# Two transformer blocks on one core: the first norm's total and spread later among the lead products, the index weights' transposes in an attention bank, the first index scores inside the q2 product

## The chip, the cores and the metric

The kernel runs on one core of a Trainium2 chip. Its time is the device time of one launch in microseconds (us). A core has TensorE (PE in the profile: matmuls, with its weight loads as PEld), VectorE (DVE), ScalarE (ACT), GpSimd (POOL) and SyncE (SP, which issues the DMAs here). Each engine runs its own list of instructions in order; between engines, order is kept by semaphores alone.

## The reference

A first block of two hybrid layers, then a second block (feed-forward, a state-space scan, dilated attention, cross attention, feed-forward), on 512 tokens of width 1024, all float32. The change lies at the start of each of the two hybrid layers, where the norm, the input projection and the sparse attention's index scores are computed:

```python
def rms_norm(x, w):
    x32 = x.astype(jnp.float32)
    y = x32 * lax.rsqrt(jnp.mean(x32 * x32, axis=-1, keepdims=True) + NORM_EPS)
    return (y * w.astype(jnp.float32)).astype(x.dtype)

# hybrid_layer
    h = rms_norm(x, norm_w)
    p = h @ w_in
...
# dsa_attention: iq, ik are index queries and keys with a partial rotation, iw the index weights
        score = jnp.einsum('bth,bths->bts', iwb,
                           jax.nn.relu(jnp.einsum('bthd,bsd->bths', iqb, ik)))
        score = jnp.where(causal[None], score, -jnp.inf)
        _, sel = lax.top_k(score, topk)
```

4 index heads of 64 dimensions, 8 attention heads of 64; top-k is 128 keys of 512.

## The kernel before

**Layout.** Activations lie transposed: 1024 channels as 8 tiles (`KD`) of 128 partitions, 512 tokens along the free axis. Every dense product of the input projection (`idx0` to `idx3`, `q0` to `q3`, `za`, `zb` and so on) gives 128 output channels for 512 tokens. To keep float32 accuracy, weight and input are each split into a rounded high part and a rest, and each of the 8 steps k is three matmuls (high x high, low weight x high, high weight x low): 24 matmuls of 128x512, all issued on L186 by `Weights.product`. ACT rounds each chunk of weights (L133), POOL subtracts to get the low part (L163), SP loads the chunks.

**Banks.** Dense products are written to two projection banks in PSUM, `proj0` and `proj1`, in turn. `layer_groups` lists the groups in PE's order, each with the engine that empties its bank ("a" is ACT, "v" is DVE); a group marked `OWN` takes no projection bank. `Groups.open` makes PE wait until the group two turns earlier has been emptied. Six more banks, `att0` to `att5`, hold attention work and the first three index products.

**The lead products.** A layer's norm needs a sum over all channels. Until it is there, PE computes `idx0`, `idx1`, `idx2` (`lead_product`) from x not yet scaled, in `att0` to `att2`. Between their steps stand the total of the squares (`norm_total`, L503, four transposing matmuls of one column) and the spread of the inverse root over all partitions (`norm_spread`, L511, four matmuls of 128 columns). The total waits for DVE's sum of squares (L490). ACT then takes the root (L521), DVE the reciprocal (L541), and PE spreads it to `att5`. DVE scales x by it (`norm_scale`, L544) and makes the low parts (L538), ACT the high parts (L529); `idx3` is the first product that reads these, with a wait at each step. In the tuple `(i, k)` i is the lead product and k its step.

**After the leads.** DVE multiplies the leads' results by the copied spread (L1304 to L1307, counted by `s_led`), rotates the index keys and two tiles of index queries (`rotate`, L1287 to L1290, counted by `s_ridx`), and shuffles the forget rows (L1317, `s_forget`). PE meanwhile does `idx3`, `q0`, the transposes of the index weights (`iwt`, L788), `q1`, the sum for the key norm (`cms`, L794), then the first eight index scores (`index_scores`, L777), `q2`, the last four scores, `q3`.

ACT's list at this place is: the move of `q0`, the read of the transposed index weights to `iwt` (L1055), the forget row's bias (L1057, waits for `s_forget`), the move of `q1` (L1018, dq), the square root of `cms`, eight relus of index scores (L1044), the move of `q2`. DVE turns each relu into a weighted score (L1324, L1326), POOL masks them, and DVE searches the top 128 (L1365, L1366) while PE goes on with dense products. The order is written out by hand; no scheduler is at work.

Of the kernel before, what the change touches and what calls it, by code (L numbers as in the profile page):

```python
# [10 lines left out]
ACT = mybir.ActivationFunctionType  # L11
AX = mybir.AxisListType

P = 128
T = 512
D = 1024
KD = D // P
TB = T // P
# [4 lines left out]
IDX_H = 4  # L23
# [3 lines left out]
KEY, GATE = 64, 96  # L27
SMALL = 3 * IDX_H
# [215 lines left out]
SC = [(b, h) for b in (3, 1, 2) for h in range(IDX_H)]  # L244


def layer_groups(l):

    toep = lambda i: [(f"toep{i}", "a")] if l == 0 else []
    g = [("idx0", OWN), ("ms", "a"), ("idx1", OWN)] if l == 0 else [("ms", "a"), ("idx0", OWN), ("idx1", OWN)]  # L250
    g += [("idx2", OWN), ("idx3", "a"), ("q0", "a"), ("iwt", "a"), ("q1", "a"), ("cms", "a"), ("q2", "a")]
    g += toep(0) + [("q3", "a")] + toep(1)
    g += [(f"za{i}", "a") for i in range(4)]
    g += [(f"zb{i}", "a") for i in range(4)] + [("at", "a")]
    g += [("kk", OWN)] + [(f"sbq{i}", "a") for i in range(4)] + [("sbk0", "a"), ("vv", OWN)]
    g += [(f"sbk{i}", "a") for i in range(1, 4)]
    for p in range(PAIRS_H):
        g += [(n, "a") for n in BEFORE_TURN[p]]
        g += [(n, "a") for n in AFTER_TURN[p]]
        g += [(f"dsa{p}", "v")]  # L260
    for p in range(PAIRS_H):
        g += [(n, "a") for n in BEFORE_SUMS[p] + AFTER_SUMS[p]] + [(f"sb{p}", "v")]
    for h in range(ML_H):
        g += [(n, "v" if n[0] in "py" else "a") for n in THIRD[h] if n[:3] not in ("num", "mls")]
    for d, k in GATES:
        g += [(f"gate{d}{k}", "a"), (f"proj{d}{k}", "v")]
    g += [(f"out{d}", "v") for d in range(KD)]
    return g


OWN = "own"
# [80 lines left out]
def here(nc):  # L352

    return -(-nc.sbuf_base // 32) * 32


def common(nc, stack):
# [49 lines left out]
    for l in range(DEPTH):  # L407
        groups += [(f"{l}.{n}", e) for n, e in layer_groups(l)]
        tiles += [(f"{l}.{n}", k, w) for n, k, w in layer_tiles()]
        tile_of.update({f"{l}.{n}": f"{l}.{t}" for n, t in layer_tile_of().items()})  # L410
# [8 lines left out]
NORMS = ["0", "1", "ffn1", "mix", "ffn2", "fin2"]  # L419
# [37 lines left out]
def lead_product(S, pe, n, result, i, lead, name):  # L457

    high, low, _ = lead

    total, spread = ((1, 3), (1, 5)) if n == NORMS[0] else ((0, KD - 2), (1, 0))

    def ready(k):
        if i == 0:
            pe.wait_ge(S.s_ll.sem, KD * LEADS.index(n) + k + 1)
        if (i, k) == total:
            if n == NORMS[0]:
                pe.wait_ge(S.s_in_first.sem, 16)
            norm_total(S, pe, n, name)
        if (i, k) == spread:  # L470
            norm_spread(S, pe, n)
    S.W.product(pe, result, S.att[i][:, :], [(high[:, k, :], low[:, k, :]) for k in range(KD)], ready=ready)
# [25 lines left out]
def norm_total(S, pe, n, name):  # L498

    out = S.G.open(pe, name)  # L500
    pe.wait_ge(S.s_sum.sem, NORMS.index(n) + 1)
    for b in range(TB):
        mm = pe.matmul(out[:, b:b + 1], S.rstd[:, b * P:(b + 1) * P], S.ones[:, 0:1], start=True, stop=True)  # L503
    S.G.close(mm)


def norm_spread(S, pe, n):

    pe.wait_ge(S.s_inverse.sem, NORMS.index(n) + 1)
    for b in range(TB):  # L510
        mm = pe.matmul(S.att[5][:, b * P:(b + 1) * P], S.norm_col[:, b:b + 1].to_broadcast([P, P]), S.ident,  # L511
                       start=True, stop=True)
    S.s_spread.on(mm)
# [38 lines left out]
def hybrid_layers(nc, stack, S, A, scratch):  # L552

    def sb(name, shape, dt=F32):

        return stack.enter_context(nc.sbuf_tensor(name, shape, dt))
# [7 lines left out]
    def sem(name, per):  # L564
        every.append(Signal(S.stack.enter_context(nc.semaphore(name)), per))
        return every[-1]
# [9 lines left out]
    xT, hT, h_parts, rstd, proj, att, G, W = S.xT, S.hT, S.h_parts, S.rstd, S.proj, S.att, S.G, S.W  # L576
# [14 lines left out]
    misc_at, misc = here(nc), sb("misc", [P, T])  # L591
# [5 lines left out]
    iwt = sb("iwt", [P, TB, IDX_H])  # L597
# [62 lines left out]
    s_ridx = sem("s_ridx", 3)  # L660
# [18 lines left out]
    s_root = sem("s_dev_root", ML_H)  # L679
    s_by_token = sem("s_by_token", ML_H)  # L680
    s_csq = sem("s_csq", 1)
    s_ir = sem("s_ir", 2)
    s_rkr = sem("s_rkr", 1)
    s_bias = sem("s_bias", 4)
    s_S = sem("s_S", 4)
# [70 lines left out]
    def tensor(pe, l):  # L756

        begin(l)
        def dense(name, ready=None):

            out = G.open(pe, name)
            if name == "idx3":
                ready = lambda k: pe.wait_ge(S.s_hl.sem, KD * l + k + 1)
            W.product(pe, name, out[:, :], h_parts, ready=ready)
# [7 lines left out]
        def index_scores(part):  # L772

            for b, h in part:
                r = slice(64 * (h % 2), 64 * (h % 2) + 64)
                bank, col = (att[4 + h % 2], WQ[1] * (h // 2)) if b == 1 else (att[h], 0)
                s_sc.on(pe.matmul(bank[:, col:col + WQ[b]], idx[r, h // 2, b * P:(b + 1) * P], idx[r, 2, 0:WQ[b]],  # L777
                                  start=True, stop=True))

        lead_product(S, pe, NORMS[l], "idx0", 0, lead_of(l), "ms")  # L780
        lead_product(S, pe, NORMS[l], "idx1", 1, lead_of(l), "ms")
        lead_product(S, pe, NORMS[l], "idx2", 2, lead_of(l), "ms")
        dense("idx3")
        dense("q0")
        out = G.open(pe, "iwt")
        pe.wait_ge(s_led.sem, s_led.base + 4)
        for b in range(TB):
            tr = pe.transpose(out[:, b * SMALL:(b + 1) * SMALL], misc[GATE:GATE + SMALL, b * P:(b + 1) * P],  # L788
                              ident[GATE:GATE + SMALL, GATE:GATE + SMALL])
        G.close(tr)  # L790
        dense("q1")
        out = G.open(pe, "cms")
        pe.wait_ge(s_csq.sem, s_csq.base + 1)
        G.close(pe.matmul(out[:, :], ones, csq, start=True, stop=True))  # L794
        pe.wait_ge(s_ridx.sem, s_ridx.base + 3)
        index_scores(SC[0:8])
        dense("q2")
        if l == 0:
            toeplitz(pe, 0)
        pe.wait_ge(s_relu.sem, s_relu.base + 4)  # L800
# [8 lines left out]
        out = G.open(pe, "at")  # L809
        pe.wait_ge(s_gates.sem, s_gates.base + 1)  # L810
        for i, rows_ in enumerate((g_a, g_m)):
            for b in range(TB):
                at = (i * TB + b) * ML_H
                tr = pe.transpose(out[:, at:at + ML_H], rows_[:, b * P:(b + 1) * P], ident[0:ML_H, 0:ML_H])
# [190 lines left out]
        for d in range(KD):  # L1005
            out = G.open(pe, f"out{d}")
# [3 lines left out]
    def scalar(act, l):  # L1010
# [40 lines left out]
        s_csq.on(act.activation(csq, ckv, ACT.Square))  # L1051
        move("q0", dq[:, 0, :], scale=HD ** -0.5)
        W.round(act, "iwt")
        bank = G.whole(act, "iwt")[:, 0:TB * SMALL].rearrange("p (a b) -> p a b", b=SMALL)
        G.empty(act.activation(iwt[:], bank[:, :, SMALL - IDX_H:SMALL], ACT.Copy), "iwt")  # L1055
        act.wait_ge(s_forget.sem, s_forget.base + 1)
        s_ir.on(act.activation(g_f, g_f, ACT.Identity, bias=vecs[0:ML_H, 46:47]))  # L1057
        move("q1", dq[:, 1, :], scale=HD ** -0.5)
# [219 lines left out]
    def vector(dve, l):  # L1278
# [36 lines left out]
        for i in range(2):  # L1315
            s_ridx.on(rotate(idx[:, i, :], dv[:, 1 + i, :], every_row))
        s_forget.on(dve.stream_shuffle(tflat[0:32, T:2 * T], misc[GATE:P, :], NEXT_FOUR))  # L1317
        G.moved(dve, "iwt")
        for n, (b, h) in enumerate(SC):
            out = score[:, OQ[b]:OQ[b] + WQ[b]]  # L1320
            dve.wait_ge(s_relu.sem, s_relu.base + n + 1)
# [270 lines left out]
        for n, (d, k) in enumerate(GATES):  # L1592
# [3 lines left out]
            bank = G.whole(dve, name)  # L1596
# [11 lines left out]
        for d in range(KD):  # L1608
            n = f"out{d}"
            bank = G.whole(dve, n)  # L1610
# [65 lines left out]
    def keys(sp, l):  # L1676
# [5 lines left out]
        for hh in range(2):  # L1682
            s_keys.on(sp.dma_start(dk[64 * hh:64 * hh + ROPE, :, :], src), 16)

    return {"keys": keys, "lead": lead_of(DEPTH), "both_vecs": both_vecs, "consts": consts, "onehot": onehot, "table": table, "spread": spread,
            "first_scalar": first_scalar, "first_vector": first_vector, "tensor": tensor, "scalar": scalar, "vector": vector, "gpsimd": gpsimd}


# [1678 lines left out]
def both_blocks(nc, A, scratch, out_dram):  # L3367

    with ExitStack() as stack:
        S = common(nc, stack)  # L3370
        with ExitStack() as first:
            one = hybrid_layers(nc, first, S, A, scratch)
# [80 lines left out]
```

## Time and profile before

| | |
|---|---|
| median of three runs | 2455.94 us |
| lowest and highest | 2454.05 and 2456.23 us |
| profiled execution | span 2453.8 us from the first to the last instruction; its page gives no time beside the span |
| PE busy | 2424.6 us (99%) |
| PE weight loads, DVE, ACT, POOL busy | 1990.4, 1122.9, 1034.1, 1262.7 us |
| mean granted clock of PE | 0.998 of full speed |

Read the table from PE: it is busy nearly all the time, so other engines' idle time matters only where PE waits for them. Times inside the trace count from the first instruction.

### The profile page before, as it was taken

To read this page: it belongs to the slowest core of one execution; us is meant where nothing else is said; L and a number is where in the kernel's file an instruction comes from. 1 tells how busy PE (TensorE), PEld (TensorE's weight loads), DVE (VectorE), ACT (ScalarE), POOL (GpSimd) and SP (SyncE) were. 2 spreads that over 40 slices of the span, in tenths; PEclk is the share of its full clock that TensorE was granted. 3 is DMA by queue.
4 is the path that set the end of the run, shared out by engine and by line. 5 is a ranking of instruction groups with operands and counts; after the bars stand their busy time and mean duration, and the time that the engine had idled before them with its cause. 6 is when DMAs were issued, how large, how long until landed. Compare 5 with 4: busy or idle time off the path is not lost.

```text
span 2453.8 us, 31921 instructions
## 1 busy us (share of the span) xinstructions
PE 2424.6 (99%) x12384; PEld 1990.4 (81%) x12384; DVE 1122.9 (46%) x2120; ACT 1034.1 (42%) x1546; POOL 1262.7 (51%) x1670
## 2 busy tenths in 40 slices
PE   7999999999999999999999999999999999999998
PEld 6787778888788787888888888878977788888887
DVE  7875765222796586432423113299266423211102
ACT  5444676323534467532443323333366534323321
POOL 5553554555564454455455554584433455555553
PEclk9999999999999999999999999999999999999999
DMA  4232221222222222232322222332222222222322
GB/s 140 95 121 75 72 76 63 95 102 95 86 95 74 86 68 77 72 99 99 112 95 95 95 95 91 134 111 79 86 69 69 76 96 95 95 95 95 102 96 86
DMA packets 64403, 224.32 MB, mean 91 GB/s; under 512 B 7368, under 2 KB 10952, under 8 KB 64125
## 3 DMA queue, kind: packets, MB, share of 16 engines
q1 hardware_dynamic: 62620, 216.49, 26.6%
q0 software_dynamic: 1632, 5.78, 0.8%
q8 instruction: 99, 1.62, 0.3%
q14 instruction: 52, 0.42, 0.1%
HBM read 219.57 MB, written 3.99 MB: 91 GB/s over the span
## 4 chain that ended last, share of the span: by engine, by line
PE 90%; DVE 6%; ACT 2%; POOL 1%; DMA 0%; issue 0%; DVEq 0%; SPq 0%; ACTq 0%
PE proj L186 79%; PE att L186 1%; PE proj L885 1%; PE att L864 1%; PE att L977 1%; PE att L875 1%; PE att L963 1%; PE att L2172 1%; PE att L918 1%; POOL weight_low L163 1%; DVE h_low L538 1%; PE att L907 1%; DVE hT L544 1%; ACT b_logits L2534 1%; DVE dk L1426 0%; DVE probs L1457 0%
## 5 line engine op out<-in xcount | busy, mean ns | idle before, releaser
L163 POOL TENSOR_TENSOR weight_low<-ring,weight_high 128x256 fp32r<-128x256 f32 x1592 | 1233.5, 807 | 1131.9 <-ACT weight_high L133 1110.9
L186 PE MATMUL proj<-h_high,weight_high 128*128 128x512 f32 x2000 | 785.6, 393 | 3.6 <-DVE h_low L538 1.6
L186 PE MATMUL proj<-h_low,weight_high 128*128 128x512 f32 x2000 | 778.7, 389 | 0.0
L186 PE MATMUL proj<-h_high,weight_low 128*128 128x512 f32 x2000 | 778.6, 389 | 0.0
L133 ACT ACTIVATE weight_high<-ring 128x1024 fp32r<-128x1024 f32 x393 | 414.2, 1054 | 424.9 <-PE proj L186 394.3
L186 PEld LDWEIGHTS proj<-h_high,weight_high 128*128 128x128 f32 x2000 | 375.5, 188 | 89.4 <-DVE h_low L538 4.6
L186 PEld LDWEIGHTS proj<-h_low,weight_high 128*128 128x128 f32 x2000 | 375.4, 188 | 78.8
L186 PEld LDWEIGHTS proj<-h_high,weight_low 128*128 128x128 f32 x2000 | 375.6, 188 | 75.6
L2770 DVE TENSOR_TENSOR b_big<-proj,b_big 128x512 f32<-128x512 f32 x42 | 29.0, 691 | 376.3 <-PE proj L186 376.3
L186 PE MATMUL proj<-b_act_high,weight_high 128*128 128x512 f32 (+1 forms) x352 | 134.9, 383 | 0.0
L186 PE MATMUL proj<-b_act_high,weight_low 128*128 128x512 f32 (+1 forms) x352 | 134.6, 382 | 0.0
L186 PE MATMUL proj<-b_act_low,weight_high 128*128 128x512 f32 (+1 forms) x352 | 134.6, 382 | 0.0
L2372 ACT ACTIVATE b_big<-proj 128x512 f32<-128x512 f32 x62 | 36.9, 595 | 194.5 <-PE proj L186 194.5
L1598 DVE TENSOR_TENSOR turned<-proj,probs 128x512 f32<-128x512 f32 x32 | 22.1, 692 | 189.3 <-PE proj L186 189.3
L2791 DVE SCALAR_TENSOR_TENSOR xT<-proj,xT 128x512 f32<-128x512 f32 x15 | 10.4, 692 | 184.5 <-PE proj L186 184.4
L186 PE MATMUL proj<-weight_high,h_high 128*128 128x256 f32 x288 | 82.4, 286 | 0.0
L186 PE MATMUL proj<-weight_high,h_low 128*128 128x256 f32 x288 | 81.5, 283 | 0.0
L186 PE MATMUL proj<-weight_low,h_high 128*128 128x256 f32 x288 | 81.5, 283 | 0.0
L186 PE MATMUL proj<-z_high,weight_high 128*128 128x512 f32 x192 | 75.8, 395 | 1.4 <-DVE raw L1499 1.4
L186 PEld LDWEIGHTS proj<-b_act_high,weight_high 128*128 128x128 f32 x352 | 66.2, 188 | 13.1 <-issue 0.2
L186 PEld LDWEIGHTS proj<-b_act_high,weight_low 128*128 128x128 f32 x352 | 66.2, 188 | 12.9
L186 PEld LDWEIGHTS proj<-b_act_low,weight_high 128*128 128x128 f32 x352 | 66.2, 188 | 12.7
(515 smaller groups left out, 3552.3 us busy)
## 6 DMA issues: line engine op xcount, KB each, us to landing
ring<-in_stream SPq DMA_DIRECT2D x398, 512.0 KB, 3.3
xT<-in_x SPq DMA_DIRECT2D x4, 512.0 KB, 6.8
idx<-gate_rows POOLq DMA_DIRECT2D x8, 256.0 KB, 4.2
out<-hT SPq DMA_DIRECT2D x8, 256.0 KB, 2.2
bias_rows<-bias_row SPq DMA_DIRECT2D x2, 512.0 KB
b_logits<-in_mem POOLq DMA_DIRECT2D x1, 1024.0 KB, 5.7
bias_rows<-bias_row SPq DMA_DIRECT2D x1, 768.0 KB
consts<-in_const SPq DMA_DIRECT2D x1, 576.0 KB, 10.2
```

The source lines that it names most:

```text
L133: self.s_high.on(act.activation(self.high[:, c % HIGH, :], self.raw[:, c % self.slots, :], ACT.Copy))
L163: self.s_low.on(pool.tensor_tensor(self.low[:, c % self.slots, cols], self.raw[:, c % self.slots, cols], self.high[:, c % HIGH, cols], ALU ...
L186: mm = pe.matmul(out, a, b, start=(k == 0 and i == 0), stop=(k == n - 1 and i == 2))
L538: S.s_hl.on(dve.tensor_tensor(S.h_low[:, k, :], S.hT[:, k, :], S.h_high[:, k, :], ALU.subtract))
L544: S.s_h.on(dve.scalar_tensor_tensor(out[:, k, :], S.xT[:, k, :], weights[:, k:k + 1], S.att[5][:, :], ALU.mult, ALU.mult))
L864: mm = pe.matmul(att[2 * bank + hh][:, col:col + WQ[b]], dq[rows(hh), p, b * P:(b + 1) * P], dk[rows(hh), p, 0:WQ[b]], start=True, stop=True)
L875: tr = pe.transpose(att[2 * bank + hh][:, col + (b - s) * P:col + (b - s + 1) * P], probs[:, hh, OQ[b] + s * P:OQ[b] + (s + 1) * P], ident)
L885: mm = pe.matmul(out[rows(hh), s * P:T], v[:, s, h * HD:(h + 1) * HD], turned[:, hh, KOFF[s]:KOFF[s] + WK[s]], start=(s == 0), stop=(s == ...
L907: mm = pe.matmul(att[3 * hh + bank][:, col:col + WQ[b]], sq_[rows(hh), p, b * P:(b + 1) * P], sk[rows(hh), p, 0:WQ[b]], start=True, stop=True)
L918: tr = pe.transpose(att[3 * hh + bank][:, col + (b - s) * P:col + (b - s + 1) * P], probs[:, hh, at:at + P], ident)
L2372: G.empty(act.activation(out, bank[:, :] if src is None else src(bank), func, **kw), name)
L2770: G.empty(dve.tensor_tensor(big[:, i, :], bank[:, :], big[:, i, :], ALU.mult), f"{n}b{i}")
```

## The change

Three edits. (1) In the first norm of the kernel alone (`NORMS[0]`, layer 0), the total moves from ahead of step 3 of `idx1` to ahead of its step 6, and the spread from ahead of step 5 of `idx1` to ahead of step 0 of `idx2`. (2) In both layers the group `iwt` no longer takes a projection bank: its transposes are written to `att3`, and ACT signals its read with a semaphore. (3) In both layers the first eight index scores move into the product `q2`, ahead of its step 4.

```diff
-    g += [("idx2", OWN), ("idx3", "a"), ("q0", "a"), ("iwt", "a"), ("q1", "a"), ("cms", "a"), ("q2", "a")]
+    g += [("idx2", OWN), ("idx3", "a"), ("q0", "a"), ("iwt", OWN), ("q1", "a"), ("cms", "a"), ("q2", "a")]
...
-    total, spread = ((1, 3), (1, 5)) if n == NORMS[0] else ((0, KD - 2), (1, 0))
+    total, spread = ((1, KD - 2), (2, 0)) if n == NORMS[0] else ((0, KD - 2), (1, 0))
...
-        out = G.open(pe, "iwt")
+        G.open(pe, "iwt")
         pe.wait_ge(s_led.sem, s_led.base + 4)
         for b in range(TB):
-            tr = pe.transpose(out[:, b * SMALL:(b + 1) * SMALL], misc[GATE:GATE + SMALL, b * P:(b + 1) * P],
+            tr = pe.transpose(att[3][:, b * SMALL:(b + 1) * SMALL], misc[GATE:GATE + SMALL, b * P:(b + 1) * P],
...
-        pe.wait_ge(s_ridx.sem, s_ridx.base + 3)
-        index_scores(SC[0:8])
-        dense("q2")
+
+        def scores_within(k):
+
+            if k == 4:
+                pe.wait_ge(s_ir.sem, s_ir.base + 2)
+                pe.wait_ge(s_ridx.sem, s_ridx.base + 3)
+                index_scores(SC[0:8])
+
+        dense("q2", scores_within)
...
-        bank = G.whole(act, "iwt")[:, 0:TB * SMALL].rearrange("p (a b) -> p a b", b=SMALL)
-        G.empty(act.activation(iwt[:], bank[:, :, SMALL - IDX_H:SMALL], ACT.Copy), "iwt")
+        G.whole(act, "iwt")
+        bank = att[3][:, 0:TB * SMALL].rearrange("p (a b) -> p a b", b=SMALL)
+        s_ir.on(act.activation(iwt[:], bank[:, :, SMALL - IDX_H:SMALL], ACT.Copy))
...
-        G.moved(dve, "iwt")
+        dve.wait_ge(s_ir.sem, s_ir.base + 2)
```

PE's list around the total (L503) and the spread (L511) of layer 0, before, from step 2 of the second lead product (`att1`):

```order
L186 MATMUL att1<-lead_high_53,weight_high 128x512 [waits s_weight_low]
L186 MATMUL att1<-lead_high_53,weight_low_50 128x512
L186 MATMUL att1<-lead_low_54,weight_high 128x512
L503 MATMUL proj0<-consts_all,rstd 128x1 [waits s_squares_summed,s_in_first]
L503 MATMUL proj0<-consts_all,rstd 128x1 x3
L186 MATMUL att1<-lead_high_53,weight_high 128x512
```

The same place now, from step 5 of that product on:

```order
L186 MATMUL att1<-lead_high_53,weight_low_50 128x512
L186 MATMUL att1<-lead_low_54,weight_high 128x512
L503 MATMUL proj0<-consts_all,rstd 128x1 [waits s_squares_summed,s_in_first]
L503 MATMUL proj0<-consts_all,rstd 128x1 x3
L186 MATMUL att1<-lead_high_53,weight_high 128x512 [waits s_weight_low]
L186 MATMUL att1<-lead_high_53,weight_low_50 128x512
L186 MATMUL att1<-lead_low_54,weight_high 128x512
L186 MATMUL att1<-lead_high_53,weight_high 128x512
L186 MATMUL att1<-lead_high_53,weight_low_50 128x512
L186 MATMUL att1<-lead_low_54,weight_high 128x512
L511 MATMUL att5<-consts_all,scal 128x128 [waits s_norm_inverse]
```

Nine matmuls of `att1` have moved from behind the total to ahead of it; six stand between total and spread, as before.

PE's list at the end of `q1`, through `cms` (L794) and the scores (L777) to `q2`, before:

```order
L186 MATMUL proj0<-h_low_49,weight_high 128x512
L794 MATMUL proj1<-dk,consts_all 128x512 [waits s_csq,s_act_moved]
L777 MATMUL att0<-idx 128x512 [waits s_ridx]
L777 MATMUL att1<-idx 128x512
L777 MATMUL att2<-idx 128x512
L777 MATMUL att3<-idx 128x512
L777 MATMUL att4<-idx 128x256
L777 MATMUL att5<-idx 128x256
L777 MATMUL att4<-idx 128x256
L777 MATMUL att5<-idx 128x256
L186 MATMUL proj0<-h_high,weight_high 128x512 [waits s_weight_low,s_act_moved]
```

The same place now, without the middle of `q2`'s first half:

```order
L186 MATMUL proj1<-h_low_49,weight_high 128x512
L794 MATMUL proj0<-dk,consts_all 128x512 [waits s_csq,s_act_moved]
L186 MATMUL proj1<-h_high,weight_high 128x512 [waits s_weight_low,s_act_moved]
L186 MATMUL proj1<-h_high,weight_low_50 128x512
...
L186 MATMUL proj1<-h_low_49,weight_high 128x512
L777 MATMUL att0<-idx 128x512 [waits s_ridx,s_index_rows]
L777 MATMUL att1<-idx 128x512
```

The scores have moved behind `q2`'s first matmul, which waits for ACT's move (`s_act_moved`) of `q1` out of the same bank. ACT's list at the place is the same as before but for the bank names; now it reads (the index weights, the forget row's bias, the move of `q1`):

```order
L1062 ACTIVATE iwt<-att3 128x16 [waits s_done]
L1064 ACTIVATE turned<-turned,vecs 4x512 [waits s_forget_row]
L1024 ACTIVATE dq<-proj1 128x512 [waits s_done]
L133 ACTIVATE weight_high<-ring 128x1024 [waits s_done,s_load0]
L1024 ACTIVATE rstd<-proj0,scal 128x512 [waits s_done]
```

Nothing has moved there.

## Rows read from the trace of the kernel before

**Rows 1.** The page, part 1: busy us, share of the span, instructions.

```profile
PE 2424.6 (99%) x12384; PEld 1990.4 (81%) x12384; DVE 1122.9 (46%) x2120; ACT 1034.1 (42%) x1546; POOL 1262.7 (51%) x1670
```

**Rows 2.** PE's waits: line, releaser, us in total, times, longest.

```profile
PE att L186 <- POOL weight_low L163: 8.7, 1, 8.7
PE proj L503 <- DVE rstd L490: 2.1, 1, 2.1
...
PE proj L186 <- ACT dq L1018: 0.7, 2, 0.3
```

**Rows 3.** Timeline, PE, first norm, layer 0: start, duration, idle before.

```profile
20.80 1.02 PE L503 MATMUL proj<-consts_all,rstd 128*128 128x1 f32 x8 [2.06 <-DVE rstd L490]
...
23.85 1.91 PE L511 MATMUL att<-consts_all,scal 128*128 128x128 f32 x8
25.41 0.62 PE L186 MATMUL att<-lead_high,weight_high 128*128 128x512 f32 x1
...
32.93 0.39 PE L186 MATMUL att<-lead_low,weight_high 128*128 128x512 f32 x1
```

**Rows 4.** Stretches of 1 us: length, engines' busy times, granted clock, DMA.

```profile
22.00:23.00 1.00, 1.00 (x5) 0.77 (x4) 0.18 (x1) 0.12 (x1) 1.00 (x3) 0.65 0.00 0
24.00:25.00 1.00, 1.00 (x7) 1.00 (x6) 0.00 (x0) 0.00 (x0) 0.00 (x0) 0.50 0.00 0
25.00:26.00 1.00, 1.00 (x6) 0.96 (x6) 0.20 (x1) 0.00 (x0) 0.00 (x0) 0.64 0.00 0
```

**Rows 5.** Timeline, PE, first norm of layer 1.

```profile
618.64 0.95 PE L503 MATMUL proj<-consts_all,rstd 128*128 128x1 f32 x8
...
621.73 0.47 PE L186 MATMUL att<-lead_high,weight_high 128*128 128x512 f32 x1
```

**Rows 6.** Timeline, PE, layer 0, q1 to the end of q2.

```profile
44.89 0.50 PE L186 MATMUL proj<-h_high,weight_high 128*128 128x512 f32 x1 [0.34 <-ACT dq L1018]
...
50.46 1.02 PE L794 MATMUL proj<-dk,consts_all 128*128 128x512 f32 x2
52.69 2.85 PE L777 MATMUL att<-idx 64*128 64x512 f32 x16 [1.21 <-DVE idx L1290]
55.47 0.50 PE L186 MATMUL proj<-h_high,weight_high 128*128 128x512 f32 x1
...
61.14 0.92 PE L725 MATMUL proj<-sv 33*12 33x448 f32 x2
```

**Rows 7.** Timeline, PE, layer 1: the starts of q1 and q2.

```profile
644.47 0.50 PE L186 MATMUL proj<-h_high,weight_high 128*128 128x512 f32 x1 [0.34 <-ACT dq L1018]
...
653.77 0.50 PE L186 MATMUL proj<-h_high,weight_high 128*128 128x512 f32 x1
```

**Rows 8.** Timeline, DVE, layer 0: sum, reciprocal, scaling, rotations, forget shuffle.

```profile
19.96 0.69 DVE L490 TENSOR_TENSOR rstd<-att,hT 128x512 f32<-128x512 f32 x1
22.16 0.18 DVE L541 RECIPROCAL scal<-scal 128x4 f32<-128x4 f32 x1 [1.50 <-ACT scal L521]
25.80 1.41 DVE L544 SCALAR_TENSOR_TENSOR hT<-xT,vecs,att 128x512 f32<-128x512 f32 x2 [3.46 <-PE att L511]
...
34.81 1.83 DVE L538 TENSOR_TENSOR h_low<-hT,h_high 128x512 fp32r<-128x512 f32 x2
...
51.54 1.10 DVE L1290 TENSOR_TENSOR idx<-idx,dv 128x512 f32<-128x512 f32 x1
...
52.67 0.72 DVE L1317 STREAM_SHUFFLE turned<-misc 32x512 f32<-32x512 f32 x1
```

**Rows 9.** Timeline, ACT: the move of q1, layer 0 and layer 1.

```profile
54.06 0.57 ACT L1018 ACTIVATE dq<-proj 128x512 f32<-128x512 f32 x1
...
650.24 0.60 ACT L1018 ACTIVATE dq<-proj 128x512 f32<-128x512 f32 x1
```

**Rows 10.** Timeline, DVE: last scorings in layer 1, first logits in layer 0.

```profile
661.00 0.42 DVE L1324 TENSOR_SCALAR raw<-probs,iwt 128x384 f32<-128x384 f32 x1 [2.43 <-ACT probs L1044]
...
166.18 0.69 DVE L1390 CUSTOM_DVE_ANT_0 probs<-att,bias 128x512 f32<-128x512 f32 x1 [6.31 <-PE att L864]
```

More of the change, by code:

```diff
@@ L681, in hybrid_layers @@
     s_csq = sem("s_csq", 1)
-    s_ir = sem("s_ir", 2)
+    s_ir = sem("s_index_rows", 3)
     s_rkr = sem("s_rkr", 1)
```

## The prediction

> **What bounds the kernel now.** Read first the page's busy times, then the list of waits of TensorE (PE). Over a span of 2453.8 us PE is busy for 2424.6 us [rows 1], and beside the first 8.7 us, which wait for weights, no wait in its list is above 2.1 us [rows 2]. So the kernel is bound by PE, and a change counts by what it does to PE's idle time and clock. Read second PE in order of time around the first norm. The total starts at 20.80, after 2.06 us idle for the sum on DVE; the spread starts at 23.85, the next product at 25.41, the last of the leads at 32.93 [rows 3]. Read third the granted clock in one-microsecond slices: 0.65 in 22 to 23, 0.50 in 24 to 25, 0.64 in 25 to 26 [rows 4]. With 0.35/0.5 = 0.7 us of the first slice and 0.36/0.5 = 0.7 of the last at the 1.2 GHz level, the low stretch runs from 22.3 to 25.7: 3.4 us, behind an idle time of 2.06 us. Layer 1 has the same total and spread with no idle time ahead: from the total to the first product behind the spread takes 621.73 - 618.64 = 3.09 us [rows 5], against 25.41 - 20.80 = 4.61 in layer 0 [rows 3], both with six products between. Last read PE from the transposes to q2 in both layers [rows 6, 7], with DVE and ACT beside [rows 8, 9].
>
> **Part 1, total and spread later (layer 0 alone).** Nine product matmuls move ahead of the total. One costs 0.23 us ((50.46 - 44.89)/24, where q1 starts at 44.89, that is 0.34 of idle time behind the four transposes at 44.13, and ends where row 50.46 starts [rows 6]). PE's last product ahead of the total ended at 20.80 - 2.06 = 18.74, so nine more end at 20.8. The sum ends on DVE at 19.96 + 0.69 = 20.65 [rows 8] and does not move, so the total starts at 20.8 as before and the 2.06 us of idle time go. The next six products hide the root and the reciprocal, which ended at 22.16 + 0.18 = 22.34 [rows 8], and the spread is wanted at 20.8 + 3.09 less its own 0.8, about 23.1. With the idle time gone I expect no low stretch here, so idx2 starts at 20.8 + 3.1 = 23.9, and idx3 at 23.9 + 24 x 0.23 + 0.1 = 29.5, against 32.93 + 0.23 = 33.16 before. PE is 3.7 us ahead.
>
> Is it kept? DVE starts its scaling behind the spread, at 25.80 before [rows 8], 0.39 us behind the next product's start. It now starts near 24.15, 1.65 us sooner, not 3.7. Its last low part ended at 34.81 + 1.83 = 36.64 [rows 8], so now at 35.0. idx3 wants it at its last step, 29.5 + 21 x 0.23 = 34.3: a new wait of 0.7 us. q0 then ends at 35.7 + 5.6 = 41.3.
>
> **Part 2, the index weights' transposes in an attention bank (both layers).** In before they use projection bank 1, and q1 has bank 0, the one that q0 has just filled: 0.34 us of idle time per layer for ACT's move of q0, 0.7 in two [rows 2]. Now q1 takes bank 1, moved a product earlier, and the wait goes. Nothing is added: still four transposes and one read by ACT. q1 starts at 41.7 and ends at 47.2; the cms pair takes 1.0 and ends at 48.2, where it ended at 51.5 before.
>
> **Part 3, the first eight index scores inside q2 (both layers).** They move behind the first 12 of q2's 24 matmuls. They waited for the rotated index rows, 1.21 us in layer 0 [rows 6]. But q2's first matmul has a wait of its own: it writes the projection bank that q1 filled, and so needs ACT's move of q1. In ACT's program that move stands behind the forget row's bias, which waits for DVE's shuffle, which stands behind the last rotation. In before the shuffle starts at 52.67 and takes 0.72 [rows 8] and the move of q1 ends at 54.06 + 0.57 = 54.63 [rows 9]. PE was then in the scores, 52.69 to 55.47 [rows 6], which hid it. Now nothing stands between cms and q2. All of this chain comes 1.65 us sooner with DVE's start, so q1 is moved at 53.0. PE arrives at 48.2 and idles 4.8 us. Queued behind that wait are q2, the scores, and with them ACT's relus and DVE's scoring.
>
> From there: q2 took 61.14 - 55.47 = 5.67, the scores 55.47 - 52.69 = 2.78 [rows 6]. I add 0.11 for one more change between kinds of product (a product's first matmul takes 0.50 [rows 6], 0.11 above the last lead's 0.39 [rows 3]). q2 with scores ends at 53.0 + 5.67 + 2.78 + 0.11 = 61.56, against 61.14: 0.4 us later, although 3.6 us of waits and low clock have gone ahead of it.
>
> The clock is the uncertain term. An idle time of 2.06 us was followed by 3.4 us at 1.2 GHz [rows 3, 4]; one of 1.21 us in layer 0 shows none. 4.8 us is above both, so I take one more low stretch of 3.4 us, on work: it costs half of it, 1.7 us. Bounds: 0 below (none) and above, if all of q2 and scores ran at the low level, 8.4. I take 1.7, the nearest row.
>
> The Trainium skill (TensorE: Matmul & The Clock Gate, What's actually happening) says that how many matmuls run slow differs between runs of one kernel, since the monitor isn't tied to the kernel's start. By it the 1.7 would be an upper value in some runs and part of it in others, and the median's sum would be between +0.4 and +2.1; one execution here can't show that.
>
> **Layer 1.** The first norm's change isn't there. q1 started at 644.47 after 0.34 us idle [rows 7] and now starts at 644.1, ends at 649.7, cms at 650.7. ACT's move of q1 ends at 650.24 + 0.60 = 650.84 [rows 9]: a wait of 0.2. q2 with the scores then ends at 650.9 + 5.7 + 2.8 + 0.1 = 659.5. Before, q2 started at 653.77 [rows 7], and by 5.67 ended at 659.45. Zero, within 0.2.
>
> **What hangs on the scores.** They come 4 to 5 us later in layer 0 (2.7 in layer 1), PE itself about 2. In layer 1 DVE idled 2.43 us ahead of the last four scorings [rows 10], which takes up most of the delay. Top-k feeds the key product and the attention's bias; DVE then idled 6.31 us for PE before its first logits [rows 10]. So I price this at nothing; if it all came through, layer 0 would add 4.7 - 2.1 = 2.6 less those 6.3, still nothing.
>
> **Sum.** Layer 0 +0.4 and +1.7, layer 1 0.0: +2.1 us. On the profiled execution that is a span of 2453.8 + 2.1 = 2455.9. The median of the runs shown, 2455.94, lies 2.1 above the span of before, and the same offset gives 2458.0 us.
>
> **Rivals.**
> - The clock doesn't fall on work behind the long wait (the low stretch falls into the idle time itself). For: PE is idle longer than any low stretch seen. Against: 1.5 us of work stood between the idle time and the low stretch in [rows 3, 4], so it comes late. Sum: +0.4, 2456.3.
> - The clock falls near 22.3 all the same, because it isn't the idle time that lowers it but the total itself. For: the low stretch began 1.5 us behind the total's start, not in the idle time. Against: the same total in layer 1 is followed by none [rows 5]. DVE's start stays at 25.8, q1 is moved at 54.65: 1.65 more, +3.8, 2459.7.
> - The waits are all hidden, that is, q2 isn't held by q1's bank. For: only that the rotated rows end at 52.65 - 1.65 = 51.0 and q2's fifth step comes at 48.2 + 2.7 = 50.9. Then q2 ends at 56.9 in layer 0, -4.2, and layer 1 gains 0.36 - 0.11: -4.5, 2451.4. Against: order and waits above; I find no way round.
> - Slower: the low level lasts through all of q2 and the scores, 8.4 us of work at half speed: +0.4 + 8.4, 2464.7. It passes 0.2% (4.9 us) once the low level covers 9 us of time. Against: the low stretch seen was 3.4 us and ended under the same products.
>
> **How the numbers follow.** Forecast 0.55, with its own range 2456.5 to 2459.5; no fall 0.18; fall at 22.3 as well 0.10; all hidden 0.05; low level lasting 0.06; else 0.06. The runs of before spread over 2.2 us, so the range that holds 8 in 10 is 2454.5 to 2461.0: it takes in the first three. 0.2% is 4.9 us, about what a measurement of this kernel tells from no change. Only the lasting low level and part of the rest pass it on the slow side, 0.08; on the fast side even the full gain falls just short, 0.03; within it 0.89.
>
> **What would show it.** Right: no idle time ahead of the total, and the granted clock 1.00 in 21 to 26; a wait of some 0.7 us in idx3 for the last low part; no wait of q1; one wait of 4 to 5 us of q2's first matmul for ACT's move of q1 (dq) near 48 in layer 0, and one under 0.5 in layer 1; granted clock 0.5 for 3.4 us near 53 to 57; the index scores without idle time ahead. Wrong: q2 starting before 50, top-k showing as a wait of PE at the key product (L823), or a difference that begins behind layer 1's q3.

## The result and the profile after

The changed kernel takes 2458.83 us (median of 20 runs, 2457.60 to 2459.62), the kernel before 2455.62 us in the same comparison (20 runs, 2453.76 to 2457.47). The ratio is 1.0012, with a 95% interval of 1.0007 to 1.0018: 3.2 us slower. The forecast was 2458.0 with a range of 2454.5 to 2461.0. The profiled execution took 2458.94 us with a span of 2457.2 us, 3.4 above the span of before.

PE's waits of the changed kernel (line, releaser, us in total, times, longest), beside [rows 2]:

```profile
PE att L186 <- POOL weight_low L163: 8.7, 1, 8.7
PE proj L186 <- ACT dq L1024: 4.6, 1, 4.6
PE proj L186 <- DVE h_low L538: 1.9, 8, 0.3
```

The 2.1 us for the sum (rstd) and the 1.2 us for the rotated rows (idx) are gone. In their place stands one wait of 4.6 us for ACT's move of q1, which the kernel before did not have: its dq row was 0.7 us in two pieces for the move of q0. Of the 1.9 us for low parts (h_low) 0.4 us are new, the two short waits below.

PE in order of time, layer 0 (start, duration, what ran, idle time before), beside [rows 3, 6]:

```profile
21.28 1.02 PE L503 MATMUL proj<-consts_all,rstd 128*128 128x1 f32 x8
...
23.64 1.05 PE L511 MATMUL att<-consts_all,scal 128*128 128x128 f32 x8
24.45 0.47 PE L186 MATMUL att<-lead_high,weight_high 128*128 128x512 f32 x1
...
34.48 0.50 PE L186 MATMUL proj<-h_high,weight_high 128*128 128x512 f32 x1 [0.21 <-DVE h_low L538]
35.63 0.50 PE L186 MATMUL proj<-h_high,weight_high 128*128 128x512 f32 x1 [0.18 <-DVE h_low L538]
42.02 0.41 PE L788 MATMUL att<-consts_all,misc 12*128 12x12 f32 x4
42.36 0.50 PE L186 MATMUL proj<-h_high,weight_high 128*128 128x512 f32 x1
47.93 1.02 PE L794 MATMUL proj<-dk,consts_all 128*128 128x512 f32 x2
53.59 0.79 PE L186 MATMUL proj<-h_high,weight_high 128*128 128x512 f32 x1 [4.64 <-ACT dq L1024]
...
59.01 2.88 PE L777 MATMUL att<-idx 64*128 64x512 f32 x16
61.82 0.50 PE L186 MATMUL proj<-h_high,weight_high 128*128 128x512 f32 x1
...
64.78 0.92 PE L725 MATMUL proj<-sv 33*12 33x448 f32 x2
```

At q1 (42.36) PE is 2.5 us ahead of before (44.89). At the matmuls behind q2 (64.78) it is 3.6 us behind (61.14). The loss lies between these two rows: 4.64 us of idle time, and q2's first twelve matmuls, which take 59.01 - 53.59 = 5.4 us where twelve take some 2.8; the 1.21 us that before waited for the rotated rows are gone from it.

The same execution in stretches of 1 us (length, busy time of PE, PEld, DVE, ACT, POOL, granted clock, DMA), beside [rows 4]:

```profile
22.00:23.00 1.00, 1.00 (x7) 0.87 (x7) 0.18 (x1) 0.26 (x1) 1.00 (x2) 1.00 0.00 0
...
52.00:53.00 1.00, 0.00 (x0) 0.00 (x0) 0.31 (x1) 0.66 (x2) 0.14 (x1) 0.64 0.00 0
53.00:54.00 1.00, 0.41 (x1) 0.41 (x2) 0.00 (x0) 1.00 (x3) 0.00 (x0) 0.50 0.00 0
...
58.00:59.00 1.00, 1.00 (x3) 0.33 (x1) 0.00 (x0) 0.00 (x0) 0.00 (x0) 0.50 0.00 0
59.00:60.00 1.00, 1.00 (x5) 0.52 (x6) 0.00 (x0) 0.00 (x0) 0.00 (x0) 0.94 0.00 0
```

No low stretch at 22 to 26 any more, but one from 52.3 (0.36/0.5 = 0.7 us of the slice) to 59.1: 6.8 us, of which 5.5 lie on work. The release of q2 is found on DVE and ACT, beside [rows 8, 9] (DVE first, then ACT):

```profile
20.44 0.69 DVE L490 TENSOR_TENSOR rstd<-att,hT 128x512 f32<-128x512 f32 x1
...
24.73 1.41 DVE L544 SCALAR_TENSOR_TENSOR hT<-xT,vecs,att 128x512 f32<-128x512 f32 x2 [1.92 <-PE att L511]
...
51.59 0.72 DVE L1324 STREAM_SHUFFLE turned<-misc 32x512 f32<-32x512 f32 x1
```

```profile
52.34 0.72 ACT L1064 ACTIVATE turned<-turned,vecs 4x512 f32<-4x512 f32 x1 [8.60 <-DVE turned L1324]
52.97 0.57 ACT L1024 ACTIVATE dq<-proj 128x512 f32<-128x512 f32 x1
```

ACT itself sat idle for 8.6 us ahead of the forget row's bias, with the move of q1's product behind it in its list. The kernel before had the same hold:

```profile
53.43 0.72 ACT L1057 ACTIVATE turned<-turned,vecs 4x512 f32<-4x512 f32 x1 [7.57 <-DVE turned L1317]
```

There PE was in the scores until 55.47, and the move of q1 had ended at 54.63. In the changed kernel nothing covers it. The move ends at 53.54 and PE starts q2 at 53.59.

The later scores held PE up nowhere behind them. DVE's slack, beside [rows 10]:

```profile
664.66 0.42 DVE L1331 TENSOR_SCALAR raw<-probs,iwt 128x384 f32<-128x384 f32 x1 [0.65 <-ACT probs L1050]
...
169.83 0.69 DVE L1397 CUSTOM_DVE_ANT_0 probs<-att,bias 128x512 f32<-128x512 f32 x1 [6.31 <-PE att L870]
```

In layer 1 DVE's idle time ahead of the last four scorings fell from 2.43 to 0.65 us, and ahead of layer 0's first logits DVE still idles 6.31 us.

### The profile page after: what moved, and what is told of

Read it like the earlier page. It is cut to its first block, busy times and chain, and to the rows that moved or that the text cites. A ratio compares the mean times of both kernels' runs of the same rounds, so it can differ in the third digit from the quotient of the medians.

```text
span 2457.2 us, 31921 instructions
## 1 busy us (share of the span) xinstructions
PE 2427.5 (99%) x12384; PEld 1991.4 (81%) x12384; DVE 1121.0 (46%) x2120; ACT 1033.6 (42%) x1546; POOL 1260.4 (51%) x1670
## 4 chain that ended last, share of the span: by engine, by line
PE 90%; DVE 6%; ACT 2%; POOL 1%; issue 1%; DMA 0%; SPq 0%; DVEq 0%; ACTq 0%
PE proj L186 78%; PE att L186 1%; PE proj L891 1%; DVE hT L544 1%; DVE h_low L538 1%; PE att L870 1%; PE att L983 1%; PE att L881 1%; PE att L969 1%; PE att L2179 1%; POOL weight_low L163 1%; PE att L924 1%; PE att L913 1%; ACT b_logits L2541 1%; DVE dk L1433 0%
```

## Experiments

All against runs of the kernel before on the same chip. "Total to toep" below is PE's time from the start of the norm's total (L503) to the start of the matmuls of L725 (`toeplitz`) behind q2 in layer 0: 61.14 - 20.80 = 40.3 us before, 64.78 - 21.28 = 43.5 in the changed kernel. It leaves out that whole executions begin up to 0.6 us earlier or later at the total.

### One edit at a time

**part1_alone**: the first edit of the change's diff, nothing else.

> The first edit alone (total and spread later, layer 0); scores stay between cms and q2. Theory (DVE's chain paces layer 0 up to the scores): the wait ahead of the total and the low stretch behind it go, but the scores wait for the rotated index rows, which come only 1.1 to 1.6 us sooner (DVE's start behind the spread): PE idles 2 to 2.5 us ahead of the scores, q2 starts at 53.8 to 54.4 instead of 55.47. A gain of 1.1 to 1.6 us against the kernel before if no low clock follows that idle time, a loss of up to 1 us if a low stretch does. Rival (PE's time ahead of idx3 is the bound): the whole 3.6 us are kept, q2 starts at 51.9.

Measured 2455.23 us against 2455.80, ratio 0.9999 (0.9990 to 1.0008): no difference that can be told. Its timeline of PE:

```profile
51.53 4.18 PE L777 MATMUL att<-idx 64*128 64x512 f32 x16 [2.22 <-DVE idx L1290]
55.64 0.79 PE L186 MATMUL proj<-h_high,weight_high 128*128 128x512 f32 x1
...
61.61 0.92 PE L725 MATMUL proj<-sv 33*12 33x448 f32 x2
```

The scores come 1.16 us sooner than at 52.69, not 3.6: DVE's chain paces this place. Behind the 2.2 us of idle time a low stretch (granted clock 0.50 in 53 to 56) lay on the scores, 4.1 us for 2.8, so q2 started at 55.64, later than the 53.8 to 54.4 expected; the rival's 51.9 is out. Total to toep is 61.61 - 21.22 = 40.4. So in this execution the first edit moved PE's idle time and its low clock from the norm to the scores, and it gains nothing alone.

**part2_alone**: `iwt` in `att3` alone.

> The second edit alone (index weights' transposes in att3). Theory: q1's wait of 0.34 us goes in both layers, but in layer 0 the wait for the rotated index rows grows by the same 0.34 (1.21 to 1.55); only layer 1 keeps it: -0.3 us. Rival (both waits were lost time): -0.7 us.

Measured 2455.18 against 2455.80, ratio 0.9997 (0.9988 to 1.0006): too small for the medians. In its trace the wait ahead of the scores is 1.76 us (1.21 before, 1.55 expected), and layer 1's total to second scores (L777, 128x384) takes 659.77 - 619.36 = 40.41 us against 659.46 - 618.64 = 40.82. Layer 1 keeps 0.4, layer 0 nothing, as the theory has it.

**part3_alone**: the scores inside q2, the rest as before.

```diff
-        pe.wait_ge(s_ridx.sem, s_ridx.base + 3)
-        index_scores(SC[0:8])
-        dense("q2")
+        def scores_within(k):
+            if k == 4:
+                pe.wait_ge(s_ridx.sem, s_ridx.base + 3)
+                index_scores(SC[0:8])
+        dense("q2", scores_within)
```

> The third edit alone (first eight scores inside q2), leads and iwt as before. Theory (q2's first matmul waits for ACT's move of q1, which waits for DVE's forget shuffle): in layer 0 PE idles from 51.5 to 54.7, 3.2 us, then the clock falls on work; q2 with the scores ends at 63.3 plus 0.9 to 3 us of low clock instead of 61.14: +3 to +5 us. In layer 1 no wait (q1 moved at 650.84, cms ends 651.0), within 0.2. Rival (changing between product and scores inside an accumulation is what costs): no long wait of q2, and each layer 1 us or more slower, layer 1 as well.

Measured 2458.80 against 2455.80, ratio 1.0014 (1.0005 to 1.0023): +3.0 us, where the whole change is +3.2. PE's timeline:

```profile
50.89 1.02 PE L794 MATMUL proj<-dk,consts_all 128*128 128x512 f32 x2
55.18 0.50 PE L186 MATMUL proj<-h_high,weight_high 128*128 128x512 f32 x1 [3.27 <-ACT dq L1023]
...
65.39 0.92 PE L725 MATMUL proj<-sv 33*12 33x448 f32 x2
```

The wait for the move of q1 was expected at 3.2 us and is 3.27; the granted clock is low from 56.4 to 59.8 behind it. Total to toep is 65.39 - 21.26 = 44.1, 3.8 more than before. Layer 1's total to second scores is 663.85 - 622.89 = 40.96, 0.1 more: breaking a product open for the scores costs next to nothing, so the rival falls.

### Take the wait away

**bias_later**: the changed kernel, with ACT's list in another order. The bias still waits for the shuffle, but nothing that PE needs stands behind it.

```diff
-        act.wait_ge(s_forget.sem, s_forget.base + 1)
-        s_ir.on(act.activation(g_f, g_f, ACT.Identity, bias=vecs[0:ML_H, 46:47]))
         move("q1", dq[:, 1, :], scale=HD ** -0.5)
         move("cms", rstd[:], ACT.Sqrt, scale=1.0 / P, bias=S.eps)
         index_relu(0, 8)
+        act.wait_ge(s_forget.sem, s_forget.base + 1)
+        s_ir.on(act.activation(g_f, g_f, ACT.Identity, bias=vecs[0:ML_H, 46:47]))
```

> The changed kernel with one more edit: ACT's bias of the forget row (the one that waits for DVE's shuffle) moves from ahead of the move of q1 to behind the first eight relus, in both layers. Theory: q2's wait of 4.6 us and the low stretch of 6.8 us in layer 0 go; q2 starts near 49, its step 4 and the scores near 51.7, no wait above 0.3; layer 0's q2 ends near 57.6 instead of 64.8, layer 1 as in the changed kernel. -7 us against the changed kernel, -3.8 against the one before. Rival (DVE's chain is the bound wherever the scores stand): the wait of 3 to 4 us reappears inside q2 ahead of the scores, and the kernel is no more than 2 us below the changed one.

Measured 2451.89 against 2455.80, ratio 0.9986 (0.9977 to 0.9995): 3.9 us below the kernel before and, with the changed kernel 3.2 above it, 7.1 below the changed one.

```profile
47.95 1.02 PE L794 MATMUL proj<-dk,consts_all 128*128 128x512 f32 x2
48.80 0.50 PE L186 MATMUL proj<-h_high,weight_high 128*128 128x512 f32 x1
51.77 2.85 PE L777 MATMUL att<-idx 64*128 64x512 f32 x16
54.55 0.50 PE L186 MATMUL proj<-h_high,weight_high 128*128 128x512 f32 x1
...
57.51 0.92 PE L725 MATMUL proj<-sv 33*12 33x448 f32 x2
```

No idle time stands in front of any of these. The forecast's step is shown by this: with q1's bank freed at once, the three edits do what they can, total to toep 57.51 - 21.32 = 36.2 us instead of 40.3. Layer 1's total to second scores is 655.60 - 615.05 = 40.55, 0.3 below before. DVE's last rotation ends only 0.15 us before these scores start (50.51 + 1.11 = 51.62), so without a shorter chain on DVE there is nothing more to win ahead of them.

**bias_only**: the same move of the bias in the kernel before.

> The kernel before with the forget row's bias moved behind the first eight relus and nothing else. Theory: q1's move was hidden by the scores, which stood ahead of q2, so nothing changes on PE: within 0.3 us of the kernel before, all waits of PE as there. Rival (ACT's late bias holds something else too): -1 us or more.

Measured 2455.61 against 2455.54, ratio 0.9997 (0.9988 to 1.0006): nothing, as long as the scores stand ahead of q2. The order of ACT's list mattered only once the third edit had taken PE's cover away.

**bias_later_old_norm**: bias_later with `total, spread = ((1, 3), (1, 5))`, as before the change.

> bias_later with the first edit undone (total and spread where they were before). Theory: once q2 isn't held, PE itself is the bound, so the 2.1 us of idle time and the 1.5 us of low clock at the first norm come back less the 1.0 us that the h_low waits took in idx3: -1.4 us in layer 0 (0.34 and 1.21 of waits gone, 0.11 added) and -0.25 in layer 1, -1.7 us against the kernel before, 2.2 above bias_later. Rival (DVE's rotations pace the scores anyway, the first edit is worth nothing): -3.9, as bias_later.

Measured 2454.95 against 2455.54, ratio 0.9995 (0.9986 to 1.0004). The trace gives -1.6 in layer 0 (total to toep 60.09 - 21.31 = 38.8) and -0.3 in layer 1 (658.14 - 617.60 = 40.54), near the -1.7 expected; the medians give only -0.6, which the interval tells neither from nothing nor from -1.7. Its runs spread from 2451.83 to 2455.89; a low clock at the norm in some of them and not in others would do that, which one profile can't show. Against it bias_later is 3.1 us faster by the medians and 38.8 - 36.2 = 2.6 by total to toep (2.2 expected): that is what the first edit is worth once q2 isn't held.

### The low clock by itself

**filled**: the changed kernel with 20 matmuls in q2's wait. Their results are not used.

```diff
+        if l == 0:
+            for j in range(20):
+                xh = h_parts[j % KD][0]
+                pe.matmul(att[4][:, :], xh[:, 0:P], xh, start=True, stop=True)
         dense("q2", scores_within)
```

> The changed kernel with 20 extra matmuls of 128x512 in layer 0, between cms and q2, whose results nobody reads (written to att4). They fill 20 x 0.23 = 4.6 us, the length of q2's wait. Theory (the low clock is a second cost of its own, brought on by PE's idle time): q2 still starts near 53.6, the granted clock stays 1.00, q2 with the scores takes 8.5 us instead of 11.2: 2.7 us below the changed kernel. Rival (the low clock comes from the scores' and q2's own mixture of shapes, or costs nothing since DVE sets the pace): the same time as the changed kernel.

Measured 2456.68 (2455.97 to 2457.57) against 2455.54 (ratio 1.0003, 0.9994 to 1.0012): +1.1 us by the medians where the changed kernel, with no run below 2457.60, is +3.2. That is 2.1 us less (2.7 expected), although PE does 4.6 us more work.

```profile
47.80 5.14 PE L806 MATMUL att<-h_high 128*128 128x512 f32 x20
53.11 0.50 PE L186 MATMUL proj<-h_high,weight_high 128*128 128x512 f32 x1 [0.17 <-ACT dq L1028]
...
61.84 0.92 PE L725 MATMUL proj<-sv 33*12 33x448 f32 x2
```

The granted clock is 1.00 from here to L725, and q2's start to L725 takes 8.7 us instead of 11.2: without the idle time there is no low clock, and in the changed kernel's profiled execution it cost 2.5 us. What is left is the loss without it: total to toep is 61.84 - 20.73 = 41.1, 0.8 above before.

**half_filled**: 10 matmuls in place of 20.

> As filled, with 10 extra matmuls instead of 20, so that PE idles some 2.3 us ahead of q2 instead of 4.6 or 0. Theory (the price of the low clock grows with the idle time): q2 starts near 53.2 to 53.6 as before, a low stretch of 3.4 us in some executions, none in others; between filled (2456.7) and the changed kernel (2458.8), 2457.0 to 2458.3. Rival (any idle time above 2 us costs the whole): as the changed kernel, 2458.8.

Measured 2457.28 (2455.74 to 2458.68) against 2455.66, ratio 1.0008 (0.9999 to 1.0017), between the two as the theory has it. Its profiled execution idled 2.41 us and shows no low stretch here:

```profile
53.70 0.50 PE L186 MATMUL proj<-h_high,weight_high 128*128 128x512 f32 x1 [2.41 <-ACT dq L1028]
```

The width of its runs fits some with one and some without, which single profiles can't show run by run.

**changed_again**: the changed kernel, profiled once more.

> The changed kernel once more, for a second look at its low stretch. Theory (q2's wait of 4.6 us always brings a low stretch onto work, but where it begins against the kernel and how long it lasts differs): a wait of 4.6 to 4.7 us again, and at least 3.4 us at 0.50 behind 50, costing 1.7 to 3.4 us between q2's start and the end of q2. Rival (the low stretch of 6.8 us is fixed by the program): the same 52.4 to 59.1 within 0.2 us.

A wait of 4.68 us again, q2 at 53.05, but the low stretch covers 52.8 to 56.2 only:

```profile
52.00:53.00 1.00, 0.00 (x0) 0.00 (x0) 0.00 (x0) 1.00 (x3) 0.00 (x0) 0.91 0.00 0
53.00:54.00 1.00, 0.95 (x2) 0.83 (x3) 0.00 (x0) 1.00 (x2) 0.00 (x0) 0.50 0.00 0
...
56.00:57.00 1.00, 1.00 (x5) 0.77 (x5) 0.00 (x0) 0.00 (x0) 0.82 (x2) 0.88 0.00 0
```

q2's start to L725 takes 63.19 - 53.05 = 10.1 us, 1.4 above filled and below the 1.7 to 3.4 expected. So the same wait is followed by 3.4 or by 6.8 us at 1.2 GHz, the price is 1.4 or 2.5 us, and the rival, a stretch fixed by the program, falls. This run took 2457.13 us, less than any of the 20 of the result, and the first profiled one 2458.94, near their median of 2458.83; how often each length comes isn't shown.

### An attempt to go further

**bias_later_early_total**: bias_later with `total, spread = ((1, 5), (1, 7))`.

> bias_later with the total ahead of step 5 and the spread ahead of step 7 of idx1, one step and one step earlier than in the changed kernel. Theory: the sum is ready at 20.5 and the total starts near 20.6 instead of 21.3, the spread near 23.0; DVE's chain starts 0.7 us sooner and idx3's waits for low parts (h_low, 0.2 us and a restart each in layer 0) shrink by about that: 0.4 to 0.7 us below bias_later. Rival (PE then waits for the sum): a wait of 0.2 us or more ahead of the total, and no gain.

Measured 2451.64 against 2455.54, ratio 0.9985 (0.9976 to 0.9993); bias_later was 2451.89. The 0.25 us between them can't be told from nothing, and the rival has the mechanism:

```profile
20.75 1.02 PE L503 MATMUL proj<-consts_all,rstd 128*128 128x1 f32 x8 [0.58 <-DVE rstd L490]
```

PE now waits 0.58 us for the sum. From the start of the sum's last addition to DVE's first scaling it takes 24.20 - 19.91 = 4.29 us here and 24.77 - 20.48 = 4.29 in bias_later: the total already followed the sum directly, so only PE's idle time grew. From the same addition to L725 it takes 56.95 - 19.91 = 37.04 us here and 57.51 - 20.48 = 37.03 in bias_later. The 0.4 to 0.7 us expected are not there.

## Why the prediction was right

- **The whole**: +2.1 was forecast, +3.2 measured by the medians, within the range and within 0.2%. The range also took in no change at all, so it is the waits that bear the forecast out. The step that carried it, q2's first matmul held by the move of q1 behind the forget row's bias, is shown twice, by part3_alone (the loss without the other edits) and by bias_later (the gain without the hold).
- **Total and spread**: the idle time ahead of the total and the low stretch behind it went. From the total to the first product behind the spread took 24.45 - 21.28 = 3.17 us, 3.09 forecast. DVE's start was forecast at 24.15 and came at 24.73, for 0.48 us of it because the sum itself came later (20.44 for 19.96). That isn't the change's doing: the six additions ahead of it take the same time, and it is the six low parts of the lead before them that took 5.97 us in this execution against 5.50. In changed_again they took 5.50 and the total started at 20.74. The other 0.1 us is the forecast's: by its own terms DVE starts at 23.9 + 0.39 = 24.29, and from the sum's start to DVE's first scaling it is 25.80 - 19.96 = 5.84 us before and 4.29 now, 1.55 us sooner for the 1.65 forecast.
- **The new waits in idx3**: 0.7 us forecast, 0.21 and 0.18 found, each with a slower first matmul behind it (0.50 for 0.39). From idx3's start to the transposes it takes 42.02 - 30.02 = 12.0 us against 44.13 - 33.16 = 11.0, so they cost 1.0. Nothing hung on it, since q2 waits for DVE's chain anyway.
- **q2's wait**: 4.8 us forecast, 4.64 and 4.68 found.
- **Layer 1**: zero forecast. From its total to the second scores took 663.12 - 622.31 = 40.81 us, 40.82 before. From cms to q2's start took 654.39 - 653.30 = 1.09 us, where part3_alone has 655.14 - 654.29 = 0.85: the wait of 0.2 that was forecast.
- **Top-k**: priced at nothing. DVE still idles ahead of its last scorings and of the first logits, as shown above, and PE has no wait for the key product.
- **The mis-sized terms**: the low clock was taken as one stretch of 3.4 us, wholly on work, 1.7 us, from a row with an idle time less than half as long. One profiled execution had 6.8 us of it, at a cost of 2.5 us, the other 3.4 us at 1.4; by the medians of the changed kernel and of filled it is 2.1. The rest of layer 0 was forecast at +0.4 and is +0.8 in filled's trace, +1.1 by its median: 0.1 us of it is DVE's start, and q2 with the scores takes 8.7 us where 5.67 + 2.78 + 0.11 = 8.56 was forecast. So both terms were small by some 0.4 us or more, and each difference of medians is itself good to 1 or 2 us only. In the profiled execution, 0.8 us more low clock and DVE's start, 0.6 us later with the sum's 0.48 in it, make the forecast's 2.1 into 3.5; PE's delay at L725 is 3.6.

The sentence taken from the Trainium skill (TensorE: Matmul & The Clock Gate, What's actually happening), that the number of slow matmuls differs between runs of one kernel, is borne out, but not in the direction in which I had read it: I had the 1.7 as an upper value, and one of the two executions went above it. The page says it of a kernel's first matmuls; the start of these traces shows it too, as the last section tells.

## What to carry to other kernels

Before moving work that waits, list every wait of the instruction that takes its place: here the moved scores had been the cover of a bank release that sat behind an unrelated wait in another engine's list. Read that other engine's list for what stands ahead of the release, and reorder it first; one such move turned a loss of 3.2 us into a gain of 3.9. A long idle time of PE can cost more than its length, because of the low clock that follows on work: 1.4 or 2.5 us here, behind 4.6 us of idle time.

## What the runs showed of the hardware

- The same idle time is not always followed by a low clock. In the kernel before, 2.06 us of it had 3.4 us at 1.2 GHz behind it; in bias_only, with the same instructions at this place and 2.07 us idle, none came:

```profile
20.73 1.02 PE L503 MATMUL proj<-consts_all,rstd 128*128 128x1 f32 x8 [2.07 <-DVE rstd L490]
...
23.89 0.48 PE L186 MATMUL att<-lead_high,weight_high 128*128 128x512 f32 x1
```

```profile
22.00:23.00 1.00, 1.00 (x6) 0.82 (x5) 0.18 (x1) 0.06 (x1) 1.00 (x2) 1.00 0.00 0
24.00:25.00 1.00, 1.00 (x7) 0.82 (x6) 0.82 (x2) 0.04 (x1) 0.00 (x0) 1.00 0.00 0
```

  The total to the first product behind the spread took 3.16 us there against 4.61, and the span was 2452.1 us against 2453.8, while the median of its runs equals that of the kernel before. A single profile of this kernel can therefore be 1.5 us off by the clock alone. How many executions pay these 1.5 us isn't shown. The time of a run lies 1.7 us above its span (2458.94 and 2457.2), which puts the profiled execution of before near 2455.5, at its median of 2455.62, and bias_only's took 2453.80, 1.8 below the median of its own runs: an estimate from these is that most do.
- Between 17 and 2440 us low stretches were 3.4 us long in six of the twelve profiled executions (part3_alone had two) and 6.8 us in one; five had none there. At the end all twelve have one, which begins between 2443 and 2452 us: behind PE's last matmuls or, as in half_filled (1.22 us for 0.71), on the last four.
- The first matmuls of this kernel were slow too, and the granted clock's column doesn't tell it. Behind the first 8.7 us of idle time they start 0.43 us apart, as in the low stretches, and not 0.23. In before this ended at 12.0, after 3.3 us:

```profile
8.69 0.76 PE L186 MATMUL att<-lead_high,weight_high 128*128 128x512 f32 x1 [8.69 <-POOL weight_low L163]
...
10.10 0.63 PE L186 MATMUL att<-lead_high,weight_high 128*128 128x512 f32 x1
10.53 0.63 PE L186 MATMUL att<-lead_high,weight_low 128*128 128x512 f32 x1
...
12.02 0.42 PE L186 MATMUL att<-lead_high,weight_low 128*128 128x512 f32 x1
12.28 0.40 PE L186 MATMUL att<-lead_low,weight_high 128*128 128x512 f32 x1
```

  In the changed kernel's execution, with the same instructions here, it lasted to 14.6, 5.9 us:

```profile
14.16 0.63 PE L186 MATMUL att<-lead_high,weight_high 128*128 128x512 f32 x1
14.59 0.47 PE L186 MATMUL att<-lead_high,weight_low 128*128 128x512 f32 x1
```

```profile
13.00:14.00 1.00, 1.00 (x4) 0.81 (x3) 1.00 (x3) 1.00 (x3) 0.59 (x1) 1.00 1.04 389
```

  So the trace of before did hold a row for a long idle time, and the starts of two executions already differ as much as the stretches behind q2's wait.
